# Issuing the next time block's pre-norm inside the current block's mixer chains, with a three-slot weight ring

## The chip, the cores and the metric

The kernel runs on all 8 cores of one Trainium2 chip, one sequence and sixteen decode samples per core, with no exchange between cores. The metric is the device time of the slowest core, in microseconds. The instruction streams of the engines (TensorE, ScalarE, VectorE, POOL for the casting DMAs, SP for the plain ones) run in program order each, and meet only at semaphores.

## What is computed

One decoder layer with three residual parts. Each part is a pre-norm, a body and a gated post-norm, and the scale, shift and gate come from a small projection of `c`:

```
h = modulate(rms_norm(x, ln_ffn1_pre), sh1, sc1)
x = x + 0.5 * g1 * rms_norm(swiglu(h, ...), ln_ffn1_post)
h = modulate(rms_norm(x, ln_mix_pre), shm, scm)
proj = h @ w_in                       # 1024 -> 3072: u, y, q, f, v, g
o_lru = rg_lru(causal_conv(u)) * gelu(y)
o_hg  = hgrn2(q, f, v, g)             # gated linear attention, 4 heads of 128, chunks of 64
x = x + gm * rms_norm([o_lru, o_hg] @ w_out, ln_mix_post)
h = modulate(rms_norm(x, ln_ffn2_pre), sh2, sc2)
x = x + 0.5 * g2 * rms_norm(swiglu(h, ...), ln_ffn2_post)
```

A core works on a prompt sequence of 2048 tokens and 1024 features, and on 16 samples of one token each. The recurrent states at the end of the sequence are outputs too.

## The kernel before

Activations lie transposed in on-chip memory: `xT` is 128 partitions x 8 feature chunks x 2048 tokens, in float32. Weights are read from HBM through POOL's DMA queue, which casts them to bf16 on the way. The program is `ffn(0)`, `mixer`, `ffn(2)`, with a barrier between them. Only the mixer is touched.

**Dependencies.** The helper class `KB` records who last wrote and read each tile, and puts a semaphore wait ahead of an instruction where its engine needs one. A tile without a slot, as `hT`, counts as one resource: a reader waits for the last write to any part of it. Each engine runs its instructions in the order in which the Python code issues them. So the order of calls in the code is the order on each queue.

**The mixer, sample part.** For the 16 samples, 24 projections of 16 columns each are done one after the other (lines 642 to 645), each with one 128-column piece of `w_in`. The pieces come through the ring `w_ring` with `NWB` slots (lines 516 and 517). `w_get` (line 544) is called at each projection and first issues all loads up to `NWB` ahead of it. A load into a slot waits for the matmuls that read the slot before. Meanwhile SP loads the samples' states.

**The mixer, prompt part.** Four time blocks of 512 tokens (line 761), each in this order:

- Pre-norm (lines 763 to 771): eight squares on ScalarE, each followed by a matmul with the constant `ones_d` that adds it into the PSUM bank `pb[7]`; Ln and Exp (`rsqrt`); then eight times a multiply on VectorE into `tmp` and an Identity with bias on ScalarE into a chunk of `hT`.
- The chains (`run_chains`, line 930): three Python generators, two HGRN chains with two heads each and one LRU chain with four channel groups, are stepped round-robin, one `yield` at a time, and so their instructions are interleaved on the queues. `proj` is one projection, eight matmuls of 128x512. The HGRN chains use PSUM banks 0 to 5, the LRU chain banks 6 and 7. A block has 24 projections: ten in the first five rounds, two in the middle, ten around the change of heads, two near the end. After the projections of a head come gates and scans, a reciprocal, transposes, the chunk matmuls, a state scan, the output matmuls and a head norm. At block 0 `run_chains` runs once dry, to record the order of the weights.
- The output projection (`wout_phase`, line 592): for each of eight column tiles a load of `wo` (two slots, POOL's queue), eight matmuls, a copy and a square on ScalarE, and a statistics matmul into `pb[7]`, which stands on TensorE's queue ahead of the next tile's matmuls. Then Ln and Exp, and eight times a multiply and an add on VectorE, which update this block's part of `xT`.

The pre-norm of block tb+1 reads another part of `xT` than the one that block tb updates. In the profile's lines `hT` is `mhT`, `sq` is `msq`, `tmp` is `mtmp`, `rstd` is `mrstd`, and the HGRN and LRU scratch tiles are `T`, `TH` and `TL`. Line 181 is the matmul helper, 192 the activation helper, 175 the DMA helper, 197, 204, 209 and 213 are VectorE's.

Of the kernel before, what the change touches and what calls it, by code (L numbers as in the profile page):

```python
# [6 lines left out]
F32 = mybir.dt.float32  # L7
BF16 = mybir.dt.bfloat16
ALU = mybir.AluOpType
AF = mybir.ActivationFunctionType  # L10
# [230 lines left out]
def _build(nc, es, stage):  # L241
# [32 lines left out]
    kb = KB(nc, es)  # L274
    pe, act, dve, pool, sp = kb.pe, kb.act, kb.dve, kb.pool, kb.sp

    def SB(name, shape, dt=F32, stack=es):
        return stack.enter_context(nc.sbuf_tensor(name, shape, dt))
# [234 lines left out]
    def mixer(last):  # L513
        A, G, sh = Acoef[1], Gcoef[1], shift(1)
        with contextlib.ExitStack() as mx:
            NWB = 6
            w_ring = [SB(f"w_ring{i}", [128, 8, 128], BF16, mx) for i in range(NWB)]
            wabd = SB("wabd", [128, 4, 128], BF16, mx)
            wxbd = SB("wxbd", [128, 4, 128], BF16, mx)
# [72 lines left out]
            def wout_phase(mixT_, ncol, ysb_fn, xdst, gsl, rs_t):  # L592
                for dcx in range(8):
                    wb = wo[dcx % 2]
                    kb.dma(pool, "w", wb[:], wout_v[:, :, dcx * 128:(dcx + 1) * 128], W=[wb])
                    py = pb[dcx % 2]
                    for kcx in range(8):
                        kb.mm(py[:, 0:ncol], wb[:, kcx, :], mixT_[:, kcx, :], kcx == 0, kcx == 7)
                    kb.A(ysb_fn(dcx), py[:, 0:ncol], AF.Copy)
                    s_ = sq[dcx % 4]  # L600
                    kb.A(s_[:, 0:ncol], py[:, 0:ncol], AF.Square)
                    kb.mm(pb[7][:, 0:ncol], ones_d[:], s_[:, 0:ncol], start=(dcx == 0), stop=(dcx == 7), inc=True)
                kb.rsqrt(rs_t, pb[7][:, 0:ncol], eps_col[:])
                for dcx in range(8):
                    t_ = tmp[dcx % 2]
                    if ncol == 512:
                        kb.stt(t_[:], ysb_fn(dcx), G[:, dcx, 0:1], rs_t, ALU.mult, ALU.mult)
                    else:
                        kb.tt(t_[:, 0:ncol], ysb_fn(dcx), rs_t, ALU.mult)
                        kb.tt(t_[:, 0:ncol], t_[:, 0:ncol], G[:, dcx, 1:17], ALU.mult)  # L610
                    kb.tt(xdst(dcx), xdst(dcx), t_[:, 0:ncol], ALU.add)
# [120 lines left out]
            with contextlib.ExitStack() as ps:  # L732
# [10 lines left out]
                for r_ in range(2):  # L743
                    HR.append({
                        "T": Tt[4 * r_:4 * r_ + 4] + [SB(f"TH{r_}_{i}", [128, 512], F32, ps) for i in range(2)],
                        "khT": SB(f"khT{r_}", [128, 512], BF16, ps), "qT": SB(f"qT{r_}", [128, 512], BF16, ps),
                        "vT": SB(f"vT{r_}", [128, 512], BF16, ps),
                        "ktok": SB(f"ktok{r_}", [64, 8, 128], BF16, ps), "vtok": SB(f"vtok{r_}", [64, 8, 128], BF16, ps),
                        "scT": SB(f"scT{r_}", [64, 8, 64], BF16, ps), "hsq": SB(f"hsq{r_}", [128, 512], BF16, ps),
                        "Zs": SB(f"Zs{r_}", [128, 128, 8], F32, ps), "AzB": SB(f"AzB{r_}", [128, 64, 8], F32, ps),  # L750
                        "Az": SB(f"Az{r_}", [128, 8], F32, ps), "Sbf": SB(f"Sbf{r_}", [128, 9, 128], BF16, ps),
                        "banks": (pb[3 * r_], pb[3 * r_ + 1], pb[3 * r_ + 2]),
                    })
                for c in range(4):
                    kb.op(dve, lambda e_, c=c: e_.memset(ub[c][:, 0:3], 0.0), W=[ub[c]])
                    kb.op(dve, lambda e_, c=c: e_.memset(S[c][:], 0.0), W=[S[c]])
# [3 lines left out]
                maskb = kc[0:64, None, K_MASK:K_MASK + 64].broadcast_to([64, 8, 64])  # L760
                for tb in range(4):
                    cols = slice(tb * 512, (tb + 1) * 512)
                    for c in range(8):
                        s_ = sq[c % 4]
                        kb.A(s_[:], Sl(xT[:, c, cols], tb), AF.Square)
                        kb.mm(pb[7][:, :], ones_d[:], s_[:], start=(c == 0), stop=(c == 7), inc=True)
                    kb.rsqrt(rstd[:], pb[7][:, :], eps_col[:])
                    for c in range(8):
                        t_ = tmp[c % 2]
                        kb.stt(t_[:], Sl(xT[:, c, cols], tb), A[:, c, 0:1], rstd[:], ALU.mult, ALU.mult)  # L770
                        kb.A(hT[:, c, :], t_[:], AF.Identity, bias=sh[:, c, 0:1])

                    def proj(pdst, fc):
                        if kb.dry:
                            dry_order.append(fc)
                            return
                        wb_ = w_get(fc)
                        for kcx in range(8):
                            kb.mm(pdst[:], wb_[:, kcx, :], hT[:, kcx, :], kcx == 0, kcx == 7)

                    def lru_chain():
                        for c in range(4):
                            uc, thr, a_, a2, thi, hs, ge = TL
                            proj(pb[6], c)
                            yield
                            proj(pb[7], 4 + c)
                            yield
                            kb.A(ub[c][:, 3:515], pb[6][:], AF.Copy)
                            yield
                            kb.A(ge[:], pb[7][:], AF.Gelu_apprx_tanh)  # L790
                            yield
                            cw_ = lambda k: cst[:, C_CONVW + 4 * c + k:C_CONVW + 4 * c + k + 1]
                            kb.ts(uc[:], ub[c][:, 3:515], cw_(3), ALU.mult, cst[:, C_CONVB + c:C_CONVB + c + 1], ALU.add)
                            for k in range(3):
                                kb.stt(uc[:], ub[c][:, k:k + 512], cw_(k), uc[:], ALU.mult, ALU.add)
                            yield
                            if tb == 3:
                                kb.cp(cP[:, c, :], ub[c][:, 512:515])
                            else:
                                kb.cp(ub[c][:, 0:3], ub[c][:, 512:515])  # L800
                            kb.A(ucb[:], uc[:], AF.Copy)
                            yield
                            kb.mm(pb[6][:], wabd[:, c, :], ucb[:], True, True)
                            yield
                            kb.mm(pb[7][:], wxbd[:, c, :], ucb[:], True, True)
                            yield
                            kb.A(thr[:], pb[6][:], AF.Tanh, bias=dc_[:, 12 + c:13 + c], scale=0.5)
                            yield
                            kb.A(thi[:], pb[7][:], AF.Tanh, bias=dc_[:, 16 + c:17 + c], scale=0.5)
                            yield  # L810
                            kb.A(a_[:], thr[:], AF.Exp, bias=dc_[:, 4 + c:5 + c], scale=dc_[:, 4 + c:5 + c])
                            yield
                            kb.A(a2[:], thr[:], AF.Exp, bias=dc_[:, 8 + c:9 + c], scale=dc_[:, 8 + c:9 + c])
                            yield
                            kb.A(a2[:], a2[:], AF.Ln, bias=one_col[:], scale=-1.0)
                            yield
                            kb.A(a2[:], a2[:], AF.Exp, scale=0.5)
                            kb.stt(thi[:], thi[:], 1.0, uc[:], ALU.add, ALU.mult)
                            kb.stt(thr[:], a2[:], 0.5, thi[:], ALU.mult, ALU.mult)
                            if tb == 0:  # L820
                                kb.ts(thr[:, 0:1], thi[:, 0:1], 0.5, ALU.mult)
                            kb.scan(hs[:], a_[:], thr[:], hst[:, c:c + 1])
                            yield
                            kb.cp(hst[:, c:c + 1], hs[:, 511:512])
                            yield
                            kb.tt(mixT[:, c, :], ge[:], hs[:], ALU.mult)
                            yield
                    def hgrn_chain(heads, R):
                        thf, d0, kk, P_, gq, d1 = R["T"]
                        osb_, t1 = kk, thf  # L830
# [97 lines left out]
                            yield  # L928

                    def run_chains():  # L930
                        chains = [hgrn_chain((0, 1), HR[0]), hgrn_chain((2, 3), HR[1]), lru_chain()]
                        while chains:
                            for g_ in list(chains):
                                try:
                                    next(g_)
                                except StopIteration:
                                    chains.remove(g_)
# [135 lines left out]
```

How the kernel before makes its waits and increments, by code:

```python
    def _wait(self, eng, need):  # L125
        for src, cnt in need.items():
            if eng.seen.get(src, 0) >= cnt:
                continue
            eng.h.wait_ge(src.sem, cnt * (16 if isinstance(src, _Chan) else 1))
            eng.seen[src] = cnt
# [15 lines left out]
    def op(self, eng, fn, R=(), W=(), inc=True):  # L146
        if self.dry:
            return
        R = self._keys(R)
        W = self._keys(W)
        self._wait(eng, self._deps(eng, R, W))
        ins = fn(eng.h)
        if inc:
            ins.then_inc(eng.sem, 1)
            eng.count += 1
            tok = (eng, eng.count)
        else:
            tok = (eng, eng.count + 1)
        self._register(tok, R, W)
# [64 lines left out]
    def finish(self):  # L224
        for ch in self.chans.values():
            if self.sp.seen.get(ch, 0) < ch.count:
                self.sp.h.wait_ge(ch.sem, ch.count * 16)
        for e in (self.pe, self.act, self.dve, self.pool):
            if e.count:
                self.sp.h.wait_ge(e.sem, e.count)
# [734 lines left out]
def barrier(kb):  # L965
    engs = [kb.pe, kb.act, kb.dve, kb.pool, kb.sp]
    for e in engs:
        for o in engs:
            if o is not e and o.count and e.seen.get(o, 0) < o.count:
                e.h.wait_ge(o.sem, o.count)
                e.seen[o] = o.count
        for ch in kb.chans.values():
            if ch.count and e.seen.get(ch, 0) < ch.count:
                e.h.wait_ge(ch.sem, ch.count * 16)
                e.seen[ch] = ch.count
    kb.res.clear()
```

## Time and profile before

| what | value |
|---|---|
| median of 2 runs | 2241.91 us (2236.11 to 2247.72) |
| the profiled execution: its time | 2237.17 us |
| its span, slowest core | 2234.6 us |
| the other cores | 2215.5 us and up |
| TensorE busy | 1445.6 us (65%) |
| VectorE busy | 744.9 us (33%) |
| ScalarE busy | 662.5 us (30%) |
| POOL busy | 325.0 us (15%) |
| HBM read | 274.13 MB |

The span runs from the first to the last instruction of the slowest core. Busy shares are means over very different parts: in the two FFNs TensorE is busy nearly all the time, in the mixer (from about 721 to 1630 us) it is not. What a change in the mixer is worth is therefore read there: which engine's wait ends last, and what released it. A timeline row gives start and duration of an instruction or of a run of equal ones; in square brackets stand the engine's idle time before it and what ended it.

### The profile page before, as it was taken

The page shows a single profiled execution, that of the slowest core. Times are in us where ns is not written, and L with a number is a line of the kernel's source. Part 1 is how long each engine was busy: PE and PEld are TensorE (multiplying, and loading weights), DVE is VectorE, ACT ScalarE, POOL GpSimd, SP SyncE. Part 2 cuts the span into 40 slices and gives each one's busy share as a digit, 9 for nine tenths or more (in the row PEclk, how much of TensorE's full clock was granted, in tenths as well). Part 3 has the DMA queues.
Part 4 walks back from the last instruction along what each step waited for, and adds up shares of the span by engine and source line. Part 5 has one row for each costly group of instructions (what it writes and reads, how often), then busy time and mean ns, then how long its engine had stood idle before and what let it go on. Part 6 is the DMA issues. An engine that isn't in the chain of part 4 may idle for free.

```text
span 2234.6 us, 24449 instructions; the slowest of 8 cores (2215.5 to 2234.6 us)
## 1 busy us (share of the span) xinstructions
PE 1445.6 (65%) x8289; PEld 669.8 (30%) x8289; DVE 744.9 (33%) x1270; ACT 662.5 (30%) x1066; POOL 325.0 (15%) x358
## 2 busy tenths in 40 slices
PE   0289989389994122565464554456549999389993
PEld 0134444134441101231222222123214444134441
DVE  0222210522204062661665476376242210521103
ACT  0321111331121014443454354344351111331121
POOL 1223311021111301121120111111001111001110
PEclk9989999699997555777776776777669999689997
DMA  7989988276762937563471445353325557436763
GB/s 183 110 85 119 129 80 80 28 81 76 83 63 22 172 45 116 57 62 33 47 69 12 43 48 51 33 57 39 33 38 76 69 61 72 114 39 77 81 65 88
DMA packets 454664, 158.46 MB, mean 71 GB/s; under 512 B 338704, under 2 KB 446224, under 8 KB 454544
## 3 DMA queue, kind: packets, MB, share of 16 engines
q0 software_dynamic: 423712, 130.31, 56.5%
q1 hardware_dynamic: 30832, 26.61, 4.2%
q8 instruction: 69, 1.13, 0.2%
q14 instruction: 51, 0.42, 0.1%
HBM read 274.13 MB, written 13.05 MB: 129 GB/s over the span
## 4 chain that ended last, share of the span: by engine, by line
PE 54%; DMA 13%; DVE 12%; issue 9%; ACT 8%; SPq 1%; POOL 1%; DVEq 0%; ACTq 0%; POOLq 0%
PE pb L181 53%; DMA wada<-w_ada 6%; DVE tmp L209 3%; DVE xT_sb L197 3%; DMA w_ring<-w_in 3%; DMA wd<-w_down 2%; DMA wo<-w_out 2%; DVE mtmp L209 2%; SPq L175 1%; ACT hy L192 1%; PE pb L185 1%; ACT L192 1%; DMA cT_sb<-cT 1%; ACT T L192 1%; DVE Zs L213 1%
## 5 line engine op out<-in xcount | busy, mean ns | idle before, releaser
L181 PE MATMUL pb<-hy,wg 128*128 128x512 bf16 x1408 | 343.7, 388 | 23.1 <-ACT hy L192 23.1
L181 PE MATMUL pb<-hy,wu 128*128 128x512 bf16 x1408 | 334.8, 381 | 0.0
L181 PE MATMUL pb<-actT,wd 128*128 128x512 bf16 x1408 | 317.9, 383 | 12.2 <-DMA wd<-w_down 12.2
L197 DVE TENSOR_TENSOR actT<-sg,pb 128x512 bf16<-128x512 f32 x176 | 120.9, 687 | 501.1 <-PE pb L181 489.3
L192 ACT ACTIVATE sg<-pb 128x512 f32<-128x512 f32 x176 | 105.2, 598 | 461.1 <-PE pb L181 461.1
L181 PE MATMUL pb<-mhT,w_ring 128*128 128x512 bf16 x768 | 190.9, 412 | 57.2 <-ACT mhT L192 57.2
L181 PEld LDWEIGHTS pb<-actT,wd 128*128 128x128 bf16 x1408 | 137.5, 98 | 178.3 <-issue 18.2
L181 PEld LDWEIGHTS pb<-hy,wu 128*128 128x128 bf16 x1408 | 138.8, 99 | 169.5 <-issue 6.0
L181 PEld LDWEIGHTS pb<-hy,wg 128*128 128x128 bf16 x1408 | 134.0, 99 | 178.3 <-issue 36.1
L175 POOL DMA_DIRECT2D w_ring<-w_in x120 | 105.6, 883 | 443.3 <-PE pb L181 382.5
L209 DVE SCALAR_TENSOR_TENSOR tmp<-hy,Gcoef,rstd 128x512 f32<-128x512 f32 x64 | 47.7, 746 | 354.4 <-ACT rstd L192 354.4
L192 ACT ACT_TABLE_LOAD x50 | 64.2, 1283 | 236.6 <-DVE e L209 62.2
L181 PEld LDWEIGHTS pb<-mhT,w_ring 128*128 128x128 bf16 x768 | 78.9, 105 | 162.9 <-issue 89.1
L192 ACT ACTIVATE hy<-pb 128x512 f32<-128x512 f32 x64 | 38.3, 598 | 277.3 <-PE pb L181 277.3
L175 POOL DMA_DIRECT2D wada<-w_ada x72 | 63.4, 882 | 291.5 <-PE pb L181 290.6
L175 POOL DMA_DIRECT2D wg<-w_gate x44 | 38.6, 877 | 448.4 <-PE pb L181 426.7
L181 PE MATMUL pb<-mixT,wo 128*128 128x512 bf16 x256 | 77.4, 457 | 21.9 <-DVE mixT L197 18.8
L181 PE MATMUL pb<-sq,ones_d 128*128 128x512 bf16 x128 | 57.3, 474 | 50.6 <-ACT sq L192 50.4
L181 PE MATMUL pb<-siluT,wada 128*128 128x17 bf16 x576 | 25.2, 172 | 95.9 <-ACT siluT L192 50.6
L175 POOL DMA_DIRECT2D wd<-w_down x32 | 43.0, 1347 | 302.6 <-PE pb L181 302.6
L175 POOL DMA_DIRECT2D wo<-w_out x40 | 35.0, 878 | 354.1 <-PE pb L181 349.8
L181 PE MATMUL pb<-qT,Sbf 128*128 128x64 bf16 x128 | 30.1, 235 | 84.3 <-ACT Sbf L192 75.5
(198 smaller groups left out, 1509.6 us busy)
## 6 DMA issues: line engine op xcount, KB each, us to landing
w_ring<-w_in POOLq DMA_DIRECT2D x120, 256.0 KB, 6.4
wg<-w_gate POOLq DMA_DIRECT2D x44, 512.0 KB, 7.6
wu<-w_up POOLq DMA_DIRECT2D x44, 512.0 KB, 8.9
wd<-w_down POOLq DMA_DIRECT2D x32, 704.0 KB, 8.7
wada<-w_ada POOLq DMA_DIRECT2D x72, 256.0 KB, 7.0
wo<-w_out POOLq DMA_DIRECT2D x40, 256.0 KB, 4.6
xT_sb<-xT SPq DMA_DIRECT2D x4, 2048.0 KB, 27.9
yT<-xT_sb SPq DMA_DIRECT2D x4, 2048.0 KB, 7.1
```

Source lines behind the costliest of these rows:

```text
L175: qeng.h.dma_start(out=_ap(out), in_=_ap(in_)).then_inc(ch.sem, 16)
L181: self.op(self.pe, lambda e: e.matmul(_ap(out), _ap(lhsT), _ap(rhs), start=start, stop=stop), R=[lhsT, rhs], W=[out], inc=inc)
L185: self.op(self.pe, lambda e: e.transpose(_ap(out), _ap(in_), _ap(ident)), R=[in_, ident], W=[out], inc=inc)
L192: self.op(self.act, lambda e: e.activation(out=_ap(out), in_=_ap(in_), func=func, **kw), R=[in_, bias, scale], W=[out])
L197: self.op(eng, lambda e: e.tensor_tensor(_ap(out), _ap(in0), _ap(in1), op), R=[in0, in1], W=[out])
L209: self.op(eng, lambda e: e.scalar_tensor_tensor(_ap(out), _ap(in0), _ap(sc), _ap(in1), op0, op1), R=[in0, sc, in1], W=[out])
L213: self.op(self.dve, lambda e: e.tensor_tensor_scan(_ap(out), _ap(d0), _ap(d1), _ap(init), op0, op1), R=[d0, d1, init], W=[out])
```

## The change

`NWB` goes from six to three. `wout_phase` uses two square buffers in place of four, and the other two are kept for the pre-norm, which also gets two multiply buffers `ptmp` and its own `prstd`. The pre-norm becomes a generator, `prenorm_chain`. For block 0 it is run through ahead of the chains. For blocks 1 to 3 it is added as a fourth chain to the `run_chains` of the block before, and gives way until the LRU chain is done and all 24 projections of that block are issued (so that `hT` and `pb[7]` are free). Its statistics matmul is issued one step behind its square. The instructions themselves, their shapes and their number are those of before.

```diff
--- before.py
+++ after.py
@@ -513,7 +513,7 @@
     def mixer(last):
         A, G, sh = Acoef[1], Gcoef[1], shift(1)
         with contextlib.ExitStack() as mx:
-            NWB = 6
+            NWB = 3
             w_ring = [SB(f"w_ring{i}", [128, 8, 128], BF16, mx) for i in range(NWB)]
             wabd = SB("wabd", [128, 4, 128], BF16, mx)
             wxbd = SB("wxbd", [128, 4, 128], BF16, mx)
@@ -597,7 +597,7 @@
                     for kcx in range(8):
                         kb.mm(py[:, 0:ncol], wb[:, kcx, :], mixT_[:, kcx, :], kcx == 0, kcx == 7)
                     kb.A(ysb_fn(dcx), py[:, 0:ncol], AF.Copy)
-                    s_ = sq[dcx % 4]
+                    s_ = sq[dcx % 2]
                     kb.A(s_[:, 0:ncol], py[:, 0:ncol], AF.Square)
                     kb.mm(pb[7][:, 0:ncol], ones_d[:], s_[:, 0:ncol], start=(dcx == 0), stop=(dcx == 7), inc=True)
                 kb.rsqrt(rs_t, pb[7][:, 0:ncol], eps_col[:])
@@ -751,6 +751,9 @@
                         "Az": SB(f"Az{r_}", [128, 8], F32, ps), "Sbf": SB(f"Sbf{r_}", [128, 9, 128], BF16, ps),
                         "banks": (pb[3 * r_], pb[3 * r_ + 1], pb[3 * r_ + 2]),
                     })
+                psq = sq[2:4]
+                ptmp = [SB(f"ptmp{i}", [128, 512], F32, ps) for i in range(2)]
+                prstd = SB("prstd", [128, 512], F32, ps)
                 for c in range(4):
                     kb.op(dve, lambda e_, c=c: e_.memset(ub[c][:, 0:3], 0.0), W=[ub[c]])
                     kb.op(dve, lambda e_, c=c: e_.memset(S[c][:], 0.0), W=[S[c]])
@@ -760,17 +763,36 @@
                 maskb = kc[0:64, None, K_MASK:K_MASK + 64].broadcast_to([64, 8, 64])
                 for tb in range(4):
                     cols = slice(tb * 512, (tb + 1) * 512)
-                    for c in range(8):
-                        s_ = sq[c % 4]
-                        kb.A(s_[:], Sl(xT[:, c, cols], tb), AF.Square)
-                        kb.mm(pb[7][:, :], ones_d[:], s_[:], start=(c == 0), stop=(c == 7), inc=True)
-                    kb.rsqrt(rstd[:], pb[7][:, :], eps_col[:])
-                    for c in range(8):
-                        t_ = tmp[c % 2]
-                        kb.stt(t_[:], Sl(xT[:, c, cols], tb), A[:, c, 0:1], rstd[:], ALU.mult, ALU.mult)
-                        kb.A(hT[:, c, :], t_[:], AF.Identity, bias=sh[:, c, 0:1])
+                    prog = {"proj": 0, "lru_done": False}
+
+                    def prenorm_chain(tb_, gated):
+                        cols_ = slice(tb_ * 512, (tb_ + 1) * 512)
+                        while gated and not (prog["lru_done"] and prog["proj"] >= 24):
+                            yield
+                        prev = None
+                        for c in range(8):
+                            s_ = psq[c % 2]
+                            kb.A(s_[:], Sl(xT[:, c, cols_], tb_), AF.Square)
+                            if prev is not None:
+                                kb.mm(pb[7][:, :], ones_d[:], prev[1][:], start=(prev[0] == 0), stop=False, inc=True)
+                            prev = (c, s_)
+                            yield
+                        kb.mm(pb[7][:, :], ones_d[:], prev[1][:], start=False, stop=True, inc=True)
+                        yield
+                        kb.rsqrt(prstd[:], pb[7][:, :], eps_col[:])
+                        yield
+                        for c in range(8):
+                            t_ = ptmp[c % 2]
+                            kb.stt(t_[:], Sl(xT[:, c, cols_], tb_), A[:, c, 0:1], prstd[:], ALU.mult, ALU.mult)
+                            kb.A(hT[:, c, :], t_[:], AF.Identity, bias=sh[:, c, 0:1])
+                            yield
+
+                    if tb == 0:
+                        for _ in prenorm_chain(0, False):
+                            pass
 
                     def proj(pdst, fc):
+                        prog["proj"] += 1
                         if kb.dry:
                             dry_order.append(fc)
                             return
@@ -825,6 +847,7 @@
                             yield
                             kb.tt(mixT[:, c, :], ge[:], hs[:], ALU.mult)
                             yield
+                        prog["lru_done"] = True
                     def hgrn_chain(heads, R):
                         thf, d0, kk, P_, gq, d1 = R["T"]
                         osb_, t1 = kk, thf
@@ -928,7 +951,11 @@
                             yield
 
                     def run_chains():
+                        prog["proj"] = 0
+                        prog["lru_done"] = False
                         chains = [hgrn_chain((0, 1), HR[0]), hgrn_chain((2, 3), HR[1]), lru_chain()]
+                        if tb < 3:
+                            chains.append(prenorm_chain(tb + 1, True))
                         while chains:
                             for g_ in list(chains):
                                 try:
```

## Rows read from the trace of the kernel before

**Rows 1.** Chain that ended last, in order of time: start us, us, what

```profile
895.07 19.39 PE pb L181 x80
...
1040.20 5.02 DMA wo<-w_out
...
1082.90 19.34 PE pb L181 x80
```

**Rows 2.** Tile `mhT`, block projections and pre-norm: idle us, times, until

```profile
  issue: 89.1, 119
  ACT mhT L192: 57.2, 4
  DVE mtmp L209: 7.2, 16
```

**Rows 3.** Timeline, all engines, block 0 to 1: start us, us, engine, instruction [idle]

```profile
1060.43 0.38 PE L181 MATMUL pb<-msq,ones_d 128*128 128x512 bf16 x1 [1.33 <-ACT msq L192]
...
1062.22 4.26 ACT L192 ACTIVATE msq<-xT_sb 128x512 bf16<-128x512 f32 x8
...
1073.48 0.69 DVE L197 TENSOR_TENSOR xT_sb<-xT_sb,mtmp 128x512 f32<-128x512 f32 x1
...
1075.83 1.54 ACT L192 ACTIVATE mhT<-mtmp,modT 128x512 bf16<-128x512 f32 x2 [0.95 <-DVE mtmp L209]
...
1081.21 1.54 ACT L192 ACTIVATE mhT<-mtmp,modT 128x512 bf16<-128x512 f32 x2 [0.25 <-DVE mtmp L209]
...
1082.90 19.32 PE L181 MATMUL pb<-mhT,w_ring 128*128 128x512 bf16 x80 [15.91 <-ACT mhT L192]
```

**Rows 4.** Waits of TensorE in the sample part, 720 to 795 us

```profile
PE pb L181 <- DMA w_ring<-w_in: 47.5, 23, 5.5
```

**Rows 5.** Timeline, end of block 0's chains and first output tile

```profile
1024.05 0.63 ACT L192 ACTIVATE T<-T 128x512 f32<-128x512 f32 x1
...
1031.31 0.59 ACT L192 ACTIVATE msq<-pb 128x512 bf16<-128x512 f32 x1
```

**Rows 6.** Timeline of POOL's issues, first projections of block 1

```profile
1087.02 0.87 POOL L175 DMA_DIRECT2D w_ring<-w_in  x1 [32.66 <-PE pb L181]
...
1101.04 0.87 POOL L175 DMA_DIRECT2D w_ring<-w_in  x1 [0.85 <-PE pb L181]
1102.77 0.87 POOL L175 DMA_DIRECT2D w_ring<-w_in  x1 [0.85 <-PE pb L181]
```

**Rows 7.** Timeline, TensorE, output projection of block 0

```profile
1045.36 3.15 PE L181 MATMUL pb<-mixT,wo 128*128 128x512 bf16 x8 [0.82 <-DMA wo<-w_out]
```

**Rows 8.** DMA issues, last column us to landing: lone; behind another; all 120

```profile
w_ring<-w_in POOLq DMA_DIRECT2D x1, 256.0 KB, 4.3
...
w_ring<-w_in POOLq DMA_DIRECT2D x1, 256.0 KB, 7.1
...
DMA to landing us min/median/max: 4.2/6.4/25.5
```

**Rows 9.** Timeline, TensorE and VectorE, mid-block projections of block 1

```profile
1143.34 16.39 PE L181 MATMUL pb<-mhT,w_ring 128*128 128x512 bf16 x64
...
1160.00 5.34 PE L181 MATMUL pb<-mhT,w_ring 128*128 128x512 bf16 x24
...
1162.95 0.69 DVE L209 SCALAR_TENSOR_TENSOR TH<-TH,pb 128x512 f32<-128x512 f32 x1 [4.58 <-ACT TH L192]
```

**Rows 10.** Timeline, TensorE and POOL, sample part

```profile
766.32 0.36 PE L181 MATMUL pb<-mhsT,w_ring 128*128 128x16 bf16 x8 [1.09 <-DMA w_ring<-w_in]
...
767.22 0.87 POOL L175 DMA_DIRECT2D w_ring<-w_in  x1 [0.58 <-PE pb L181]
...
789.16 0.36 PE L181 MATMUL pb<-mhsT,w_ring 128*128 128x16 bf16 x8 [1.12 <-DMA w_ring<-w_in]
```

**Rows 11.** Stretches: length, busy us (count) PE, PEld, DVE, ACT, POOL; PEclk, DMA, GB/s

```profile
1083.00:1102.00 19.00, 19.00 (x80) 8.20 (x80) 6.35 (x11) 5.88 (x9) 7.92 (x9) 0.90 0.95 89
...
1227.00:1247.00 20.00, 11.46 (x46) 4.18 (x46) 0.00 (x0) 6.49 (x13) 4.37 (x5) 1.00 0.73 69
```

## Prediction

> **What bounds the kernel now.** I read the chain of waits first, to see which stretch the change can touch at all. In the mixer the chain runs through the projections: ten of them in a row (80 matmuls) open each of the four time blocks, the first at 895.07 us, the second 187.8 us later [rows 1]. Then I read the idle time ahead of those projections: TensorE waits 57.2 us in four waits for the last write of `mhT`, the pre-norm's output [rows 2]. The timeline shows one such wait whole [rows 3]. The last statistics matmul of the output projection ends at 1060.81. ScalarE then does Ln and Exp for the post-norm, VectorE runs its sixteen residual instructions to 1074.17, and only in the queue behind them come the eight multiplies of the next pre-norm, each with an Identity on ScalarE. The first projection starts at 1082.90. So TensorE has 22.1 us without useful work, three times in the kernel (block 0 has no predecessor).
>
> Last I looked at what the change pays with, the weight ring. With six slots no projection of a block waits for a weight: among the releasers of the `mhT` matmuls there is no DMA [rows 2]. In the sample part (24 projections on 16 columns) it is otherwise: TensorE waits for the ring 23 times, 47.5 us [rows 4].
>
> **The change part by part.** *The boundary.* Squares and statistics of the next block are issued between the last steps of the HGRN chains (counted by the code's yields the LRU chain needs 64 rounds and the HGRN chains 72, so the pre-norm starts in round 65). rsqrt and the eight multiply/Identity pairs follow after the chains, ahead of `wout_phase` on every queue. The projections then need nothing behind the last statistics matmul, so the 22.1 us go. Two things come late instead.
>
> First, three squares of 0.53 us (eight take 4.26 us [rows 3]) stand in ScalarE's queue ahead of things that the HGRN tail waits for: one ahead of `hsq`, two ahead of Ln. Partly they run while ScalarE would wait, so I take 1.1 us of 1.6. Second, the eight Identities stand in ScalarE's queue ahead of the first copy of the output projection. From the old Exp end at 1024.68 plus 1.1 [rows 5]: three more squares to 1027.4, statistics to 1028.1, Ln and Exp to 1029.6, the first Identity 0.95 later as now, at 1030.5, the eight in 6.9 us (1075.83 to 1082.75 now [rows 3]) to 1037.4. Copy and square of the first output tile then end at 1038.45; they ended at 1031.90 [rows 5]. That is 6.6 us later, and the statistics matmul that waits for the square holds TensorE's whole queue. VectorE's multiplies lie in its idle time there. So 22.1 - 6.6 = 15.5 us of each boundary remain. `sq[dcx % 2]` costs nothing: the statistics matmul of each column tile already stands ahead of the next tile's matmuls on TensorE. The two-deep squares of block 0 are within 1 us. SP's queue carries none of the moved work.
>
> *The ring of three.* Load i+2 may start only when projection i-1 has ended, and POOL issues in order, the `wo` loads too. A projection takes 1.73 us at the high clock (1101.04 to 1102.77); its slot's load is issued 2.45 us after its start (the tenth starts 17.4 us into the burst, at 1100.3) [rows 6]. From landing to matmul it is 0.14 us: a `wo` load, 1040.20 plus 5.02, matmul at 1045.36 [rows 1, 7]. So a slot comes round in 2.45 + L + 0.14 us and serves one of three projections; L is the landing time. Three projections take 5.2 us, so up to L = 2.6 nothing would wait. The trace has no burst on three slots, so I bound L: 4.3 us for a lone load; 6.4 us, the median of all 120, most with several others in flight [rows 8]. With at most three in flight and pauses between I take the middle, 5.3: a turn of 7.9 us.
>
> The sum for a burst. After an idle stretch the first projection is slow (its slot's load is issued 4.12 us after its start, 1082.90 to 1087.02 [rows 3, 6]): projections 3, 6 and 9 start at 4.12 + 5.44 = 9.56, 17.45 and 25.3 us, and the burst ends 1.9 us later, at 27.2 instead of 19.3. That is 7.9 us lost in block 0. The mid-block burst took 20.2 us (1143.34 to 1163.6, the end of its last group less one projection) and would take 27.6 with its two small matmuls: 7.4 us, four times, 29.6 us. It is on the path: VectorE stands idle 4.58 us before the multiply that needs the last two projections [rows 9]. A burst right behind the output projection starts at the high clock: waits end at 7.9, 15.8 and 23.7, its end is 25.6 against 19.3, 6.3 us lost. VectorE is not the limit there: residual work to 13.4 us after the statistics, a memset of 1.0, and 6.35 us of its work in a burst [rows 11] make 20.8. Each boundary nets 15.5 - 6.3 = 9.2 us, three 27.6 us.
>
> The sample part: up to 765 us the state loads share the DMA, which always has work, so three in flight lose nothing. Then 14 loads take 22.9 us (766.3 to 789.2) [rows 10]. With three slots each costs (5.3 + 0.9 from matmul to issue + 0.14)/3 = 2.11 us, 29.6 in all: 6.7 us lost.
>
> Sum: 7.9 + 29.6 + 6.7 - 27.6 = +16.6 us. The profiled execution took 2237.17 us (span 2234.6), 4.7 under the median of the runs; so 2254 us. By L = 4.3: 4.9 + 17.6 + 2.0 - 36.6 = -12 us, 2225. By L = 6.4: 11.2 + 42.8 + 11.8 - 17.7 = +48 us, 2285.
>
> **The rivals.** *The lone-load price* (L about 4.3, because three slots thin the traffic out): 2225 us. For it: 4.3 us stands in a mid-block row. Against: a load issued 2 us behind another already shows 7.1 us [rows 8].
>
> *The clock falls in the waits, and the kernel ends over 2% slower.* Place: the bursts, where TensorE would idle some 2.3 us in every turn. In the output projection an idle time of 0.82 us, close behind another, is followed by eight matmuls in 3.15 us, where a projection's eight take 1.73 [rows 6, 7]. If the first projection after each wait runs at the low clock (1.2 of 2.4 GHz), its slot returns 1.7 us later: projections 6 and 9 start 1.7 and 3.4 later and the last itself is slow, 5 us per burst, 40 us in eight: 2294. It passes 2% from about 4 us per burst on at L = 5.3, or at L = 6.4 without any loss of clock. Against: in another output projection the granted clock was 1.00 with TensorE busy 11.46 of 20 us [rows 11]. The Trainium skill, "TensorE: Matmul & The Clock Gate", section "HAM oscillation", says that a loop which alternates short matmul stretches with DMA waits can start every stretch throttled. The 3.15 us row agrees with it, the window at 1.00 does not; by it the time would be the 2294.
>
> *The full gain.* If loads land in 2.6 us or less, the turn of three slots is no longer than three projections and the ring hides. Each boundary then keeps 15.5 us plus 1.9 for the warm start, less 3.4 because VectorE is ready only at 20.8: 42 us in three, 2195. Against it stands every landing: the fastest of 120 took 4.2 us [rows 8]. For it speaks a rule of the Trainium skill, "DMA: Bandwidth & Descriptors", section "Anatomy of one DMA": 2.0 us plus bytes over 436 GB/s, an estimate of 2.6 us for 256 KB. The trace disagrees by 1.6 us at its best.
>
> **How the numbers follow.** Forecast 0.55 (its own range 2238 to 2276), lone-load price 0.22, slow 0.18, full gain 0.05. Two per cent, about what a measurement of this kernel tells from no change, is 45 us: 2197 and 2287. Faster holds about half of the full gain, 0.03; slower is 0.18; the rest is 0.79. The range of 2225 to 2290 takes in both bounds of L and leaves out the full gain and part of the slow case.
>
> **What would show it.** Right: one wait for `mhT` left of four; new waits of TensorE for `w_ring` inside the bursts, two or three of some 2 us each; bursts of 25 to 28 us; eight Identities between the first output tile and its copy; landings near 5.3 us. Wrong: bursts still at 20 us (then the full gain), landings of 4.3, a granted clock in the bursts well under the 0.90 of now [rows 11], or a VectorE that ends the stretch behind the boundary in TensorE's place.

## The result: the boundary wait goes, and the ring takes it back

The changed kernel took 2261.65 us (median of 13 runs, from 2251.67 up), the kernel before, run beside it, 2244.06 us. The ratio is 1.0091, with a 95% interval of 1.0065 to 1.0118: slower by 0.9%, some 20 us, where 2254 us had been forecast and 16.6 us more than before. Three of the 13 runs took longer, up to 2392.68 us, with one die's cores at a granted clock of 0.75 to 0.81 against 0.83 on the other; ratios and intervals, and the median times of the experiments below, are those of the other runs. The profiled execution's span is 2257.4 us.

The releasers of the block projections come first (tile `mhT`: idle us of TensorE, times, until), the rows that answer [rows 2]:

```profile
  DMA w_ring<-w_in: 52.3, 46
  ACT mhT L192: 9.5, 1
```

Three of the four waits for the pre-norm are gone; the one left is block 0's. In their place stand 46 waits for weights, 52.3 us, where there was none. The timeline of TensorE around the end of block 0 shows both ends of it and answers [rows 3, 6]; start us, us, instruction, and in brackets the idle time before it:

```profile
1049.40 2.48 PE L181 MATMUL pb<-mixT,wo 128*128 128x512 bf16 x7
1060.09 0.58 PE L181 MATMUL pb<-msq,ones_d 128*128 128x512 bf16 x1 [8.22 <-ACT msq L192]
...
1086.86 0.38 PE L181 MATMUL pb<-msq,ones_d 128*128 128x512 bf16 x1 [1.33 <-ACT msq L192]
1087.08 5.34 PE L181 MATMUL pb<-mhT,w_ring 128*128 128x512 bf16 x24
1094.21 1.89 PE L181 MATMUL pb<-mhT,w_ring 128*128 128x512 bf16 x8 [1.79 <-DMA w_ring<-w_in]
1097.07 3.70 PE L181 MATMUL pb<-mhT,w_ring 128*128 128x512 bf16 x15 [0.97 <-DMA w_ring<-w_in]
...
1109.90 1.89 PE L181 MATMUL pb<-mhT,w_ring 128*128 128x512 bf16 x8 [1.05 <-DMA w_ring<-w_in]
```

The first projection of block 1 runs straight behind the last statistics matmul (1087.08 against 1086.86), with no gap. Three projections run on the three loaded slots, and from the fourth on TensorE waits for a load nearly every time. At the top TensorE stands idle 8.22 us after the first output tile. In the kernel before it was 1.38 us:

```profile
1032.04 0.58 PE L181 MATMUL pb<-msq,ones_d 128*128 128x512 bf16 x1 [1.38 <-ACT msq L192]
```

ScalarE's timeline of the changed kernel tells why: the eight Identities end just where the tile's copy begins.

```profile
1057.43 1.54 ACT L192 ACTIVATE mhT<-ptmp,modT 128x512 bf16<-128x512 f32 x2 [0.25 <-DVE ptmp L209]
1058.88 0.58 ACT L192 ACTIVATE T<-pb 128x512 f32<-128x512 f32 x1
```

Next the landing times of all 120 ring loads (minimum, median, maximum), then the waits of TensorE in the sample part, then VectorE's idle time ahead of the gate multiply in the middle of block 1; they answer [rows 8], [rows 4] and [rows 9]:

```profile
DMA to landing us min/median/max: 4.1/5.4/16.4
```

```profile
PE pb L181 <- DMA w_ring<-w_in: 59.1, 23, 7.9
```

```profile
1179.80 0.69 DVE L209 SCALAR_TENSOR_TENSOR TH<-TH,pb 128x512 f32<-128x512 f32 x1 [8.41 <-ACT TH L192]
```

The median landing is 5.4 us where 5.3 was put in. VectorE's idle time went from 4.58 to 8.41 us, so the longer burst delays what follows.

One profile is one core, and cores differ by some 30 us. So I cut the timelines of all eight cores at the same instructions and took the mean of each stretch. The sample part runs from its first to its last projection. The opening burst runs from a block's first projection to ScalarE's second gate Tanh, the middle burst from the head norm's matmul to the fourth gate Tanh, the tail from there to the first output matmul; "output" is first to last output matmul, "boundary" from there to the next block's first projection. All in us; what a row sums over is in brackets.

```
                                  before   after   difference   forecast
sample part                         55.9    64.9       +9.0       +6.7
sample part to block 0             106.5   107.8       +1.3     within 1
opening burst, block 0              19.6    26.9       +7.3       +7.9
middle burst (4 blocks)             20.6    27.8    4 x +7.2    4 x +7.4
opening burst, blocks 1 to 3        19.6    25.0    3 x +5.4    3 x +6.3
tail, blocks 0 to 2                 50.6    52.2    3 x +1.6    3 x +1.1
output, blocks 0 to 2               31.6    37.8    3 x +6.2    3 x +5.5
boundary (3)                        24.0     1.5    3 x -22.5   3 x -22.1
sum                                                   +18.5      +16.6
```

### The profile page after: what moved, and what is told of

It reads as the page before. It is cut to its first block, busy times and chain, and to the rows that moved or that the text cites. A ratio compares the mean times of both kernels' runs of the same rounds, so it can differ in the third digit from the quotient of the medians.

```text
span 2257.4 us, 24330 instructions; the slowest of 8 cores (2227.3 to 2257.4 us)
## 1 busy us (share of the span) xinstructions
PE 1435.6 (64%) x8150; PEld 666.1 (30%) x8289; DVE 742.0 (33%) x1270; ACT 662.9 (29%) x1066; POOL 325.7 (14%) x358
## 4 chain that ended last, share of the span: by engine, by line
PE 48%; DMA 19%; DVE 11%; issue 10%; ACT 8%; SPq 2%; POOL 0%; DVEq 0%; ACTq 0%; POOLq 0%; another core or an unknown queue 0%
PE pb L181 48%; DMA w_ring<-w_in 8%; DMA wada<-w_ada 6%; DVE tmp L209 3%; DMA wo<-w_out 2%; DVE xT_sb L197 2%; SPq L175 2%; DMA wd<-w_down 2%; ACT hy L192 1%; PE pb L185 1%; ACT msq L192 1%; DVE Zs L213 1%; DVE TL L209 1%; ACT Sbf L192 1%; DMA cT_sb<-cT 1%
## 5 line engine op out<-in xcount | busy, mean ns | idle before, releaser
L181 PE MATMUL pb<-hy,wg 128*128 128x512 bf16 x1361 | 335.3, 387 | 25.4 <-ACT hy L192 22.3
L181 PE MATMUL pb<-actT,wd 128*128 128x512 bf16 x1378 | 311.0, 380 | 12.0 <-DMA wd<-w_down 10.4
L181 PE MATMUL pb<-mhT,w_ring 128*128 128x512 bf16 x752 | 194.5, 410 | 70.1 <-DMA w_ring<-w_in 52.3
L181 PE MATMUL pb<-msq,ones_d 128*128 128x512 bf16 (+1 forms) x71 | 31.6, 463 | 89.4 <-ACT msq L192 89.4
```

The lines of the kernel that those rows point to most:

```text
L181: self.op(self.pe, lambda e: e.matmul(_ap(out), _ap(lhsT), _ap(rhs), start=start, stop=stop), R=[lhsT, rhs], W=[out], inc=inc)
```

## The experiments

Each kernel is compared with the kernel before on the same chip. Stretches are means over the eight cores, cut as above.

**Six slots, with the overlap.** The change's `ptmp` and `prstd` take 6 KB a partition, just what three ring slots free. Here the pre-norm uses the post-norm's buffers and the ring keeps its six slots:

```diff
-            NWB = 3
+            NWB = 6
-                ptmp = [SB(f"ptmp{i}", [128, 512], F32, ps) for i in range(2)]
-                prstd = SB("prstd", [128, 512], F32, ps)
+                ptmp = tmp
+                prstd = rstd
```

> The changed kernel with six ring slots again; the pre-norm uses the buffers of the post-norm (two multiply buffers, one rstd), which makes the room. Theory (the three-slot ring is what eats the gain): the mean over the cores of the sample projections goes back from 64.9 to about 56 us, the bursts from 27.9 to about 20.5 us, no wait for w_ring inside blocks; the boundaries keep 22.5 - 1.6 - 6.3 = 14.6 us each, so about 43 us under the kernel before, near 2202 us, ratio 0.981. Rival (the overlap itself costs, by crowding ScalarE and VectorE at the boundary, and the ring matters little): within 1% of the kernel before, 2235 to 2260 us.

Measured: 2198.88 us, ratio 0.9808 (0.9756 to 0.986). The middle bursts are at 20.6 us (three blocks), the sample part at 57.2. The releasers in tile `mhT`, then VectorE's timeline behind the boundary of block 0:

```profile
  ACT mhT L192: 9.5, 1
  DMA w_ring<-w_in: 8.3, 6
```

```profile
1072.39 0.75 DVE L209 SCALAR_TENSOR_TENSOR mtmp<-T,Gcoef,mrstd 128x512 f32<-128x512 f32 x1 [30.58 <-ACT mrstd L192]
...
1088.64 1.92 DVE L204 TENSOR_SCALAR T<-T,dcoef 128x512 f32<-128x512 f32 x4 [0.29 <-issue]
1090.48 0.68 DVE L209 SCALAR_TENSOR_TENSOR TH<-TH,pb 128x512 f32<-128x512 f32 x1
```

The ring took the gain. 43 us less than before were expected, and 1.9% came, which is 43 us. "No wait for w_ring" was too strong, since six waits with 8.3 us are left. VectorE now works almost without a pause from the residual update to the gate multiply at 1090.48, 19.8 us after the last statistics matmul (1070.72): behind the boundary it is VectorE that limits, not TensorE. The warm first projection brings nothing for that reason: opening burst plus what follows up to the middle burst are 60.5 us (18.9 + 41.6, the second over blocks 1 and 3) against 59.9 before (19.6 + 40.3).

**Three slots, without the overlap.**

```diff
-            NWB = 6
+            NWB = 3
```

> The kernel before with three ring slots and nothing else. Theory: the sample part loses 9 us and eight bursts lose 7.2 to 7.3 us each, together about 67 us: near 2311 us, ratio 1.030, with the boundary wait of 22 us unchanged. Rival (the overlap costs, the ring little): only the sample part's 9 us, near 2253 us, ratio 1.004. Rival (the clock falls in the ring waits): more than the theory, 2330 us and up, with a granted clock in the mid-block bursts well under 0.9.

Measured: 2303.64 and 2305.39 us, ratio 1.0256 (1.0208 to 1.0304). Tile `mhT` again:

```profile
  ACT mhT L192: 57.2, 4
  DMA w_ring<-w_in: 43.3, 40
```

The boundary waits are as before, and the ring waits are of the same kind as in the changed kernel (40 of them, where that had 46). Sample part 64.6 us, opening burst of block 0 26.8, of blocks 1 to 3 26.6, middle bursts 27.6: with the differences of these rows that is 8.7 + 7.2 + 3 x 7.0 + 4 x 7.0 = 65 us for the ring alone (67 expected). The whole came out at 2.6%, or 57 us. The output projections were 1.1 us shorter each here, which is some 4 of the missing 8 us; the rest is not explained. The rival of the falling clock wanted 2330 us and more. The overlap without the ring gains 43 us and the ring without the overlap costs 57 (by the ratios): together about +14, near the +20 measured for both.

**Three slots and shared buffers: the control.**

```diff
-                ptmp = [SB(f"ptmp{i}", [128, 512], F32, ps) for i in range(2)]
-                prstd = SB("prstd", [128, 512], F32, ps)
+                ptmp = tmp
+                prstd = rstd
```

> The changed kernel with the pre-norm on the post-norm's buffers, still three ring slots: the control for e1_ring6. Theory (the buffers are never wanted at the same time, so sharing costs and gains nothing): as the changed kernel, ratio 1.009, bursts 27 to 28 us, near 2263 us. Rival (part of the gain of e1_ring6 came from the shared buffers): under 2245 us.

Measured: 2263.61 us, ratio 1.0086 (1.0054 to 1.0117), middle bursts 27.3 us. Sharing the buffers does nothing by itself, so the 2.8% between this kernel and the one with six slots are the ring's.

**Four and five slots.** As the kernel with six slots, with `NWB = 4` and `NWB = 5`.

> As e1_ring6 with four slots. Theory of the turn: a slot comes round in 7.9 us and now serves one of four projections, 1.97 us each against 1.73, so a burst from cold loses about 1.8 us instead of 7.2, a warm one next to nothing beside VectorE, the sample part about 1 us: some 10 us over e1_ring6, near 2212 us, ratio 0.986. Rival (each missing slot costs the same, about 59/3 us): 40 us over e1_ring6, near 2241 us, ratio 1.0.

> As e1_ring6 with five slots. Theory of the turn: 7.9/5 = 1.58 us a projection, under the 1.73 that it takes, so no burst waits: bursts within 0.5 us of e1_ring6 (20.6 us), sample part within 1.5 us of it, total within 6 us of it, ratio 0.980 to 0.984. Rival (each missing slot costs something in the bursts): bursts of 21.5 us and more, over 2210 us.

Measured: four slots 2217.07 us, ratio 0.9874 (0.983 to 0.9919); five slots 2211.38 us, ratio 0.9862 (0.9832 to 0.9892). The stretches say more than the totals (the last row is each core's median over its 120 loads, in the mean of the cores; the landing time of a load runs from its issue to its arrival):

```
slots                             3       4       5       6
sample part                    64.9    58.4    57.0    57.2
opening burst, block 0         26.9    22.5    20.3    20.2
opening burst, blocks 1 to 3   25.0    20.3    18.9    18.9
middle burst                   27.8    22.9    21.1    20.6
median landing of a load        5.4     5.6     5.8     6.6
```

Releasers in tile `mhT` with four slots, and with five:

```profile
  DMA w_ring<-w_in: 13.1, 14
```

```profile
  DMA w_ring<-w_in: 4.3, 5
```

The loss is not the same for each slot: of the middle burst's 7.2 us the fourth slot gives back 4.9, the fifth 1.8, the sixth 0.5. That is the turn of a slot against the 1.73 us of a projection: 7.9/3 is 2.6, 7.9/4 is 2.0, 7.9/5 under it. Four slots still lost 2.3 us per burst and not 1.8; with the landing of 5.6 us that was measured there, in place of 5.3, the same sum gives 2.4. Both totals came out higher than expected: by the ratios four slots are 15 us over six where 10 were, five slots 12 us over six where at most 6 were. The stretches of four slots explain all of it, those of five some 5 us. The intervals of both overlap that of six slots, so the totals alone do not separate them, and for five slots they do not decide between the theory and its rival (over 2210 us); its middle bursts, at 21.1 us, are at the edge of what the theory allowed.

**The Identities between the output tiles.** As the kernel with six slots, with one multiply/Identity pair issued behind each tile's square:

```diff
                     kb.mm(pb[7][:, 0:ncol], ones_d[:], s_[:, 0:ncol], ...)
+                    if between is not None:
+                        between(dcx)
...
+                    def apply_between(dcx):
+                        for c in ((dcx,) if dcx < 6 else (6, 7) if dcx == 6 else ()):
+                            prenorm_apply(tb + 1, c)
```

> As e1_ring6, and the eight multiply/Identity pairs of the next pre-norm are issued one behind each output tile's copy and square instead of all ahead of the first copy. Theory (the eight Identities ahead of the first copy make the output projection late, 5.3 to 7.4 us per boundary): about 16 us less than e1_ring6, near 2186 us, ratio 0.974, the output projection back at 31 to 32 us. Rival (the output projection is late through its weight loads or the clock, not through ScalarE's queue): no change against e1_ring6.

Measured: 2179.98 us, ratio 0.9715 (0.9661 to 0.9769): by the ratios 21 us less than with all Identities in front, where 16 were expected. The output projection is back at 31.1 us from 37.9. TensorE's timeline with all Identities in front (six slots), and then with the pairs between:

```profile
1033.10 3.62 PE L181 MATMUL pb<-mixT,wo 128*128 128x512 bf16 x8
1043.80 0.59 PE L181 MATMUL pb<-msq,ones_d 128*128 128x512 bf16 x1 [7.08 <-ACT msq L192]
```

```profile
1040.58 3.19 PE L181 MATMUL pb<-mixT,wo 128*128 128x512 bf16 x7
1045.58 0.38 PE L181 MATMUL pb<-msq,ones_d 128*128 128x512 bf16 x1 [1.81 <-ACT msq L192]
```

ScalarE's queue in the second of them, the first tile's square and then one Identity:

```profile
1044.84 0.59 ACT L192 ACTIVATE msq<-pb 128x512 bf16<-128x512 f32 x1
1045.32 0.72 ACT L192 ACTIVATE mhT<-mtmp,modT 128x512 bf16<-128x512 f32 x1
```

So it was ScalarE's order that made the output projection late, and not the weight loads or the clock.

**Squares and statistics between the output tiles too.** The same kernel was run again beside it as the measure.

```diff
+                    SQ_AT = ((0, 1, 2), (3, 4, 5), (6, 7))
+                    AP_AT = {3: (0,), 4: (1, 2), 5: (3, 4), 6: (5, 6, 7)}
+                    def pre_stat(c, buf):
+                        kb.mm(pb[6][:, :], ones_d[:], buf[:], start=(c == 0), stop=(c == 7), inc=True)
...
-                            chains.append(prenorm_chain(tb + 1, True))
```

> The kernel of e4_apply_in_wout once more, as the measure for e5_pre_in_wout: ratio 0.9715, 0.967 to 0.977.

> As e4_apply_in_wout, and the squares and statistics leave the HGRN tail too: they go between the output tiles, with their sum in pb[6], and block 0 squares into four buffers again. Theory (the squares in ScalarE's queue cost the tail 1.3 to 1.9 us per boundary, the two-deep squares of block 0 1.3 us): the tail back at 50.5 us from 52, the output projection within 0.7 us of 31, 4 to 5 us less than e4_again, ratio about 0.9695. Rival (ScalarE is too full between the output tiles): the output projection 2 us and more longer, and no gain or a loss against e4_again.

Measured: the repeat 2180.66 us, ratio 0.9714 (0.969 to 0.9738); this kernel 2180.10 us, ratio 0.9715 (0.9692 to 0.9737). No gain. The tail went from 51.9 to 50.9 us and the stretch ahead of block 0 from 107.3 to 106.0, as the theory has it in kind. The output projection went from 30.6 to 31.4 (the two profiles of the repeated kernel have 31.1 and 30.6). What is left of the difference, some 2 us, is under what these runs resolve (0.24% is 5 us). TensorE's timeline shows the moved statistics in the idle time that was there, and the wait behind them shorter, as planned:

```profile
1051.01 0.81 PE L181 MATMUL pb<-msq,ones_d 128*128 128x512 bf16 x3
1052.50 0.38 PE L181 MATMUL pb<-msq,ones_d 128*128 128x512 bf16 x1 [0.68 <-ACT msq L192]
```

But the idle time did not take in all of the work that was moved there. In the mean of the cores TensorE's idle time between the first and the last output matmul fell by 1.8 us only, from 10.6 to 8.8, while the eight statistics are some 2.2 us of work (0.81 us for three). The rest of the 0.8 us is open. So the best version is the six-slot ring with the pairs between the output tiles, 2.9% under the kernel before.

## Why the prediction was right, step by step

- **The 22.1 us at each boundary.** Right: 22.5 in the mean of the cores. The first projection follows the statistics matmul directly.
- **What comes late instead.** 1.1 us in the tail and 5.5 in the output projection were forecast, 1.6 and 6.2 measured, both a little under-sized. The mechanism of the second is shown by the experiment that moves the Identities: the output projection, 37.9 us with all Identities in front, came back to 31.1, under the 31.6 of before. For the first, moving the squares gave 1.0 us back, which is more than half of it; the rest is not shown. The two-deep squares of block 0, put within 1 us, cost 1.3, and four buffers gave that back.
- **The turn of a slot.** The term that mattered most was the landing time L, put at 5.3 us between 4.3 and 6.4; the median is 5.4. That it hit was partly luck, since 5.3 was only the middle of two bounds, and the two bounds alone gave 2225 and 2285 us. From it 7.9, 7.4 and 6.3 us per burst were worked out and 7.3, 7.2 and 5.4 measured. The warm bursts lost less than forecast; the nine loads of the one at 1087 landed in 5.2 us in the median, those of the middle burst at 968 in 5.6. As forecast, VectorE is not the limit behind the boundary on three slots: it stands idle ahead of the gate multiply and waits for ScalarE's Tanh, which waits for the projection.

```profile
1109.72 0.69 DVE L209 SCALAR_TENSOR_TENSOR TH<-TH,pb 128x512 f32<-128x512 f32 x1 [3.06 <-ACT TH L192]
```

- **The sample part.** Mis-sized: 9.0 and not 6.7 us. The term that was wrong is the landing time there, 5.3 us: in the mean of the cores the median of its last loads is 5.9, and with that the prediction's sum gives 2.31 us a load. The last 14 loads took 2.30 us each in the mean of the cores and not 2.11 (2.46 on the profiled core, 758.11 to 792.51). That the shared stretch ahead of them loses nothing held: its nine loads took 33.0 us on the profiled core, before and after, and 33.6 and 32.7 in the mean of the cores.

```profile
725.09 0.36 PE L181 MATMUL pb<-mhsT,w_ring 128*128 128x16 bf16 x8 [3.34 <-DVE mhsT L197]
...
758.11 0.36 PE L181 MATMUL pb<-mhsT,w_ring 128*128 128x16 bf16 x8 [1.07 <-DMA w_ring<-w_in]
...
792.51 0.36 PE L181 MATMUL pb<-mhsT,w_ring 128*128 128x16 bf16 x8 [3.67 <-DMA w_ring<-w_in]
```

- **The lone-load price and the full gain** fell with the landings: the median was 5.4 us and not 4.3, and the fastest of 120 took 4.1 and not 2.6. The rule of the Trainium skill, "DMA: Bandwidth & Descriptors", section "Anatomy of one DMA" (2.0 us plus bytes over 436 GB/s, an estimate of 2.6 us) is under every landing of this load in every kernel here. What a ring that hides would have brought is now measured with six slots: 43 us under the kernel before, where 42 had been worked out, and VectorE as the limit behind the boundary was foreseen.
- **The clock in the waits** fell as a rival. Stretches of the changed kernel (length, busy us and count of PE, PEld, DVE, ACT, POOL, granted clock, DMA share, GB/s), a middle burst and a warm opening burst:

```profile
968.00:996.00 28.00, 21.15 (x82) 8.17 (x83) 9.08 (x16) 9.67 (x16) 8.03 (x9) 0.92 0.79 72
...
1087.00:1112.00 25.00, 18.72 (x82) 7.42 (x81) 17.29 (x30) 7.42 (x12) 8.07 (x9) 1.00 0.93 88
```

The granted clock is 0.92 and 1.00, not under the 0.90 of [rows 11]. On the profiled core it fell in three places behind a wait for the ring: over the next eight matmuls it was 0.76 behind a wait of 2.05 us, 0.68 behind 2.33 and 0.53 behind 2.42. Behind waits of 2.12 and 2.19 us it stayed at 1.00, so the length of the wait alone does not tell. Of the 334 such waits on all eight cores, 22 were followed by a projection under 0.97. One of the three places, in block 3's opening burst:

```profile
1469.90 2.68 PE L181 MATMUL pb<-mhT,w_ring 128*128 128x512 bf16 x8 [2.33 <-DMA w_ring<-w_in]
```

The rule of the Trainium skill, "TensorE: Matmul & The Clock Gate", section "HAM oscillation", that a loop which alternates short matmul stretches with DMA waits can start every stretch throttled, agrees with this row in kind; the other 312 waits show no such loss, so it does not make every stretch slow here. Most waits were shorter than drawn. Block 0's opening burst has seven, of 0.45 to 1.09 us, one ahead of each projection from the fourth on, where three of some 2.3 us were drawn; two of the seven:

```profile
908.03 1.89 PE L181 MATMUL pb<-mhT,w_ring 128*128 128x512 bf16 x8 [0.84 <-DMA w_ring<-w_in]
...
919.13 1.89 PE L181 MATMUL pb<-mhT,w_ring 128*128 128x512 bf16 x8 [1.09 <-DMA w_ring<-w_in]
```

There the picture of the forecast was wrong, though not its sum.

- **The sum.** The mechanism is the forecast's, but that the stretches add up to +18.5 us where +16.6 were forecast is partly luck. What was put too low (sample part and the stretch behind it, tail, output) comes to 7.2 us, what was put too high or gained more than forecast (bursts, boundaries) to 5.3, and the two nearly cancel.

## What to carry to other kernels

Before a prefetch ring is cut to pay for buffers, work out a slot's turn (consume, issue, land) over the number of slots and hold it against the time of one use; the loss starts about where the turn passes it and then grows fast. Allow for a landing time that depends on the depth of the ring. Look first whether the new buffers can share with ones that are never in use at the same time: here that cost nothing and was worth 2.8%. And work that is pulled ahead of a stage lands ahead of it on in-order queues too: spread it between the stage's own steps.

## What the runs showed of the hardware

The landing time of the same 256 KB load is no constant: its median over a core's 120 loads was 5.2 to 5.4 us with three slots, 5.5 to 5.7 with four, 5.7 to 6.0 with five and 5.6 to 8.1 with six (5.6 to 6.4 in the kernel before), over all eight cores, and no load landed in under 4.1 us. From three to five slots each slot added makes the loads land later (5.4, 5.6 and 5.8 us in the mean of the cores), and still the waits for them shrink. The transfers themselves were not the limit on three slots, since the same loads came faster with four: a middle burst took 22.9 us and not 27.8.
